# Two expert stages of a decoder step: one tile's weighted sum moved to TensorE, and the convolution's loads moved ahead of the expert rows

## The chip, the cores and the metric

The program runs on one core of one Trainium2 chip. The metric is the device time of one execution in microseconds (us); before the change the median of three runs is 1717.96 us.

## The reference, cut to what matters

One step through two trunk layers serves 512 prompt tokens and 8 sample tokens, 1024 wide, in float32. Layer 0 is a mixer (window attention and mLSTM), layer 1 a Conformer convolution; each is followed by a hierarchical mixture of experts (32 experts, two per token), and a last RMSNorm ends the step. The change touches the end of each mixture, the norm that follows it, and the convolution's loads:

```python
for layer in range(DEPTH):
    h = rmsnorm(x, norm_mix[layer])
    ...
    x = x + y
    x = x + hier_moe(rmsnorm(x, norm_ffn[layer]), ...)
return rmsnorm(x, norm_final), ...

def hier_moe(...):
    ...
    yb = lax.map(expert_block, (xb, block_e)).reshape(n_slots, D)
    out = jnp.zeros((n_tok + 1, D)).at[slot_tok].add(yb * slot_w[:, None])[:n_tok]
```

So each token's row gets `x + w0 * y0 + w1 * y1`, where y0 and y1 are the rows that its two experts made.

## The kernel before, in words

The 520 tokens lie in `X` as five tiles: tiles 0 to 3 have 128 prompt tokens each, tile 4 (`TT`) has the 8 samples. The program is one mixer part, `moe_part(0)`, `conv_part()`, and `moe_part(1, final=True)`. Every part ends in a barrier of all engines (`part_ends`), so the convolution begins when the slowest engine is through with `moe_part(0)`.

In `moe_part` the 32 experts run one after the other. SyncE's queue (SP) loads each expert's three matrices, 2 MB each, into a ring of three slots (L1543); GpSimd (POOL) gathers an expert's token rows from DRAM and scatters its results into `y_rows` in DRAM; TensorE (PE) multiplies; ScalarE (ACT) and VectorE (DVE) evacuate. `last_out` (L1785) writes the scatters of the last three experts: it waits until DVE has copied the result (`y_made`), copies the list of rows, waits for that copy, then issues the scatter.

**The end of an expert stage.** SP waits for all scatters (`await_scatters`, L1778) and loads the rows back: for each tile two transfers, one per choice k, 512 KB each, into `comb(t, k)` (L1854); the samples' two are 32 KB each. DVE adds them to `X`: `summed(t)` is two `scalar_tensor_tensor` instructions (`combine`, L1508), each waiting for its own row transfer. ACT squares the tile with an accumulated sum (`tail_square`, L1513) and takes the root (`tail_root`, L1519); DVE inverts it (L2045) and scales the tile by it and by the gain. In layer 0 the scaling is `norm1.scale` (L227), PE turns the tile by eight transposes (`norm1.turn`, L241), ACT copies them out (`norm1.copies`, L218). In the last layer the scaled tile (L2051) goes to the output (`out_dma`, L455). Layer 0 sums the samples later, at the start of `conv_part`.

**What SP's queue holds around it in layer 0.** SP issues in program order. After the last expert's matrices come the next norm's gain and, once expert 30's gate and up matrices are used, the first half of the convolution's first weights (`load_w1(sp, 0, ...)`: two transfers of 2 MB, L1878). Then the ten row transfers, the convolution's state rows (two of 480 KB, L1865), after the first tile's sum the convolution's vectors (`w_dw` with 31 rows of 4 KB, three single rows, `b_pw1` with two; L1868 to L1871), and the second half of the first weights (again two of 2 MB). PE's last work of the part is to turn the vectors by eight small transposes (L1917); for this it waits until all five have landed. The first matrix product of the convolution is `glu(0)` (L2183).

The vectors wait for the first tile's sum because their place, `C["vrows"]`, lies in the part of the ring where that tile's rows land:

```python
C["vrows"] = C["y"].rearrange("p a b -> p (a b)")[:, 0:D]
```

Of the kernel before, what the change touches and what calls it, by code (L numbers as in the profile page):

```python
# [80 lines left out]
def build(nc, A, O):  # L81
# [5 lines left out]
    with ctx:  # L87
# [1393 lines left out]
        C["vrows"] = C["y"].rearrange("p a b -> p (a b)")[:, 0:D]  # L1481
# [29 lines left out]
        def tail_square(act, squares, t):  # L1511
            r = rows(t)
            nc.scalar.activation(HN1[0:r, t, :], X[0:r, t, :], ACT.Square, accum_out=SM[0:r, t:t + 1])  # L1513
            nc.scalar.activation(SM[:, 16 + t:17 + t], part[:, 0:1], ACT.Square).then_inc(squares, 1)
# [36 lines left out]
        class Pass:  # L1551
# [260 lines left out]
        def moe_part(layer, final=False):  # L1812
# [6 lines left out]
            END = {n: sem("end_" + n) for n in "gain_in squares roots made".split()}  # L1819
            tiles = range(NT if final else TT)  # L1820

# [6 lines left out]
            def moe_sp(sp, layer):  # L1828
# [17 lines left out]
                if not final:  # L1846
                    sp.wait_ge(main_pass.s["gate_done"], main_pass.at("gate_done", NE - 1, 0))
                    sp.wait_ge(main_pass.s["up_done"], main_pass.at("up_done", NE - 1, 0))
                    load_w1(sp, 0, w1a_in)
                main_pass.await_scatters(sp, 0)  # L1850
# [11 lines left out]
                else:  # L1862
                    st_conv = A["state_conv"][0]
                    for j in range(2):
                        sp.dma_start(C["strows"][0:4 * ROW0, j, :], st_conv[4 * j:4 * j + 4].rearrange("b k c -> (b k) c")).then_inc(st_in, 16)  # L1865
                    sp.wait_ge(RE["combined"], 1)
                    V_ = C["vrows"]
                    sp.dma_start(V_[0:CK, :], A["w_dw"][0]).then_inc(vec_in, 16)  # L1868
                    for i, n in enumerate(("b_dw", "ln_conv_g", "ln_conv_b")):
                        sp.dma_start(V_[CK + i:CK + i + 1, :], A[n]).then_inc(vec_in, 16)  # L1870
                    sp.dma_start(V_[CK + 3:CK + 5, :], A["b_pw1"][0].rearrange("(a d) -> a d", a=2)).then_inc(vec_in, 16)  # L1871
                    load_w1(sp, 1, w1b_in)
# [27 lines left out]
            def moe_pe(pe, layer):  # L1900
# [45 lines left out]
            def moe_dve(dve, layer):  # L1946
# [95 lines left out]
                def scaled(t):  # L2042
# [3 lines left out]
                    if not final:  # L2046
                        norm1.scale(dve, t)
                        return
# [540 lines left out]
```

## Time and profile before

| | |
|---|---|
| median of 3 runs | 1717.96 us (1712.19 to 1721.13) |
| the profiled execution | 1714.08 us; its span, first to last instruction, 1712.3 us |
| PE matmul busy | 1372.7 us, 80% of the span |
| DVE, ACT, POOL busy | 458.3, 343.0, 305.2 us |
| moved by DMA | 477.80 MB, 279 GB/s on average |
| mean granted clock of TensorE | 0.928 of full speed |

Times in the trace are us from the span's start. The mixer ends near 388, the experts of layer 0 run from there to 863, `glu(0)` starts at 899, the experts of layer 1 run from about 1207 to 1680, and the last instruction is at 1712. A row of the timeline gives start and duration, engine, line of the kernel, operation, output<-input, how many instructions were merged, and in brackets how long the engine had been idle and what ended that. SPq is the DMA queue of SyncE; the duration of a row of it is the time in which the queue issues, not the transfer. "To landing" is the time from issue until the transfer's semaphore is complete.

### The profile page before, as it was taken

The numbers are of one execution on the slowest core, as the hardware profiler recorded it, in microseconds if no ns is written. First come the engines' busy times: TensorE is split into PE (matmuls) and PEld (weight loads), VectorE is DVE, ScalarE is ACT, GpSimd is POOL, SyncE is SP. The second block draws the span as 40 slices with busy tenths as digits, with TensorE's granted clock in tenths as the row PEclk, the third lists the DMA queues.
The fourth block names the chain that finished last, engine by engine and source line by source line (L and its number), as shares of the span: only waits on it lengthen the run. The fifth ranks groups of instructions, "written<-read, shape, count | busy, mean of one in ns | idle before, by whom it ended". The sixth has DMA issues, their size and how long they took to land. (4 is left out here: it accounts for less than half of the span.)

```text
span 1712.3 us, 20946 instructions
## 1 busy us (share of the span) xinstructions
PE 1372.7 (80%) x7966; PEld 755.2 (44%) x7966; DVE 458.3 (27%) x994; ACT 343.0 (20%) x732; POOL 305.2 (18%) x403
## 2 busy tenths in 40 slices
PE   5999989939977777777739998686799877777771
PEld 3544555625544444444424444453455444444440
DVE  1066444241100100100034987224111000100004
ACT  3144323121100000000022544442111000000002
POOL 1110010111211111111106757000121111111110
PEclk9999868869999999999969999788899999999996
DMA  7810110489999999999983005003999999999994
GB/s 206 259 51 1 19 31 13 53 342 418 419 420 420 420 421 420 420 421 420 403 303 141 0 0 203 15 13 156 379 419 419 421 421 421 419 420 419 421 409 187
DMA packets 99154, 477.80 MB, mean 279 GB/s; under 512 B 25586, under 2 KB 28690, under 8 KB 49912
## 3 DMA queue, kind: packets, MB, share of 16 engines
q1 hardware_dynamic: 86040, 452.41, 65.5%
q0 software_dynamic: 13056, 24.62, 5.3%
q8 instruction: 35, 0.57, 0.1%
q14 instruction: 23, 0.19, 0.0%
HBM read 467.24 MB, written 28.27 MB: 289 GB/s over the span
## 5 line engine op out<-in xcount | busy, mean ns | idle before, releaser
L1618 PE MATMUL psum<-ring,arena 128*64 128x256 f32 x4096 | 472.0, 385 | 94.2 <-DMA ring<-in_w_expert_up 56.2
L1618 PEld LDWEIGHTS psum<-ring,arena 128*64 128x64 f32 x4096 | 293.9, 138 | 254.7 <-DMA ring<-in_w_expert_up 78.0
L1639 PE MATMUL psum<-ring,arena 128*64 128x512 f32 x1024 | 242.3, 615 | 77.4 <-issue 75.7
L1742 POOL COPY arena<-arena 128x1 int32 (+1 forms) x122 | 23.2, 190 | 841.3 <-DVE arena L1720 645.5
L1639 PEld LDWEIGHTS psum<-ring,arena 128*64 128x64 f32 x1024 | 80.5, 140 | 194.6 <-issue 190.9
L1720 DVE COPY arena<-psum 128x512 f32<-128x512 f32 x64 | 44.3, 691 | 329.7 <-PE psum L1639 329.7
L2183 PE MATMUL psum<-arena,ring 128*128 128x512 f32 x256 | 113.2, 601 | 1.5 <-PEq L121 1.5
L1711 DVE TENSOR_TENSOR arena<-psum,arena 128x256 f32<-128x256 f32 x64 | 27.2, 424 | 304.3 <-ACT arena L1683 304.3
L2426 DVE SCALAR_TENSOR_TENSOR psum<-arena,psum 128x512 f32<-128x512 f32 x136 | 102.8, 756 | 14.4 <-PE psum L2197 9.8
L1677 ACT ACTIVATE arena<-psum 128x512 f32<-128x512 f32 x64 | 38.2, 597 | 322.1 <-PE psum L1605 322.1
L2144 POOL TENSOR_TENSOR ring<-ring 128x512 f32<-128x512 f32 x72 | 91.6, 1273 | 37.9 <-ACT ring L2324 24.3
L1714 DVE TENSOR_TENSOR arena<-arena,psum 128x256 f32<-128x256 f32 x64 | 26.9, 421 | 237.1 <-PE psum L1618 237.1
L1687 ACT ACTIVATE arena<-psum 128x256 f32<-128x256 f32 x64 | 24.6, 384 | 309.9 <-PE psum L1627 309.9
L2183 PEld LDWEIGHTS psum<-arena,ring 128*128 128x128 f32 x256 | 49.3, 193 | 63.1 <-issue 63.1
L1752 POOL DMA_INDIRECT arena<-h_rows,arena x64 | 66.9, 1045 | 54.7 <-POOL arena L1742 54.7
L1683 ACT ACTIVATE arena<-psum 128x256 f32<-128x256 f32 x64 | 24.6, 384 | 251.4 <-PE psum L1618 251.4
L1749 POOL DMA_INDIRECT y_rows<-arena x58 | 59.4, 1025 | 51.2 <-POOL arena L1742 51.2
L798 PE MATMUL psum<-ring 128*128 128x512 f32 x128 | 64.1, 659 | 0.7 <-ACT ring L889 0.7
L1605 PE MATMUL psum<-keep,arena 128*128 128x128 f32 x256 | 48.6, 313 | 19.1 <-DMA arena<-h_rows,arena 19.1
L2324 ACT ACTIVATE ring<-arena 128x512 f32<-128x512 f32 x80 | 55.3, 717 | 34.3 <-POOL ring L2144 33.5
L2282 PE MATMUL psum<-ring 128*128 128x512 f32 x128 | 59.8, 628 | 0.0
L593 PE MATMUL psum<-ring,arena 128*128 128x512 f32 x128 | 56.7, 593 | 0.0
(408 smaller groups left out, 1242.9 us busy)
## 6 DMA issues: line engine op xcount, KB each, us to landing
ring<-in_w_expert_gate SPq DMA_DIRECT2D x64, 2048.0 KB, 34.3
ring<-in_w_expert_up SPq DMA_DIRECT2D x64, 2048.0 KB, 34.5
ring<-in_w_expert_down SPq DMA_DIRECT2D x64, 2048.0 KB, 34.5
ring<-in_w_pw SPq DMA_DIRECT2D x4, 2048.0 KB, 25.1
ring<-y_rows SPq DMA_DIRECT2D x16, 512.0 KB, 6.9
ring<-in_w_in_mix SPq DMA_DIRECT2D x3, 2048.0 KB, 42.3
ring<-in_w_out_mix SPq DMA_DIRECT2D x1, 4096.0 KB, 18.7
ring<-in_w_pw SPq DMA_DIRECT2D x1, 4096.0 KB, 12.8
```

The costliest lines, as they stand in the source:

```text
L593: last = nc.tensor.matmul(P_, HT[:, k, t * 128:(t + 1) * 128], WN[:, k, 136 + w * 512:648 + w * 512], start=first, stop=end)
L798: last = nc.tensor.matmul(P[:, 4 + hf, :], mix(k)[:, t * 128:(t + 1) * 128], WO[:, k, hf * 512:(hf + 1) * 512], start=(k == 0), stop=(k == ...
L1605: last = nc.tensor.transpose(P[:, 0, c * 128:(c + 1) * 128], xk[:, c, :], ident)
L1618: last = nc.tensor.matmul(P[q * CAP:(q + 1) * CAP, bank, 0:HF], Q["xt"][:, c, h, :], w[:, h, c, q * HF:(q + 1) * HF], start=(h == 0 and c ...
L1639: last = nc.tensor.matmul(P[q * CAP:(q + 1) * CAP, 4, :], Q["hidt"][:, c, h, :], ring(u)[2][:, h, c, q * HB:(q + 1) * HB], start=(h == 0 a ...
L1749: pool.indirect_dma_start(out=y_half, out_offset=off, in_=Q["yb"][:, u, :], in_offset=None, bounds_check=2 * YROWS - 1, oob_is_err=False). ...
L1752: pool.indirect_dma_start(out=Q["xg"][:, u, :], out_offset=None, in_=h_half, in_offset=off, bounds_check=2 * TOK - 1, oob_is_err=False).th ...
L2144: G.tensor_tensor(acc, old, C["term"][:, m % 3, :], ALU.add).then_inc(F["term_used"], 2 if j == 1 else 1)
L2183: last = nc.tensor.matmul(P[:, 2 * (c % 2) + g, :], w, HT[:, k, 0:NP_], start=(k == 0), stop=(k == KT - 1))
L2282: last = nc.tensor.matmul(P[:, 4 + hf, :], C["y"][:, k, cols(t)], W2[:, k, hf * 512:(hf + 1) * 512], start=(k == 0), stop=(k == CT - 1))
L2324: nc.scalar.activation(C["term"][:, m % 3, :], C["ext"][:, c, at:at + NP_], ACT.Copy, scale=tap(c, at)).then_inc(F["term_made"], 1)
L2426: link(V.scalar_tensor_tensor(out=y, in0=C["ext"][:, c, j:j + NP_], scalar=tap(c, j), in1=y, op0=ALU.mult, op1=ALU.add))
```

## The change

It has four parts.

1. **SP's order in layer 0.** The state rows, the vectors and the second half of the first weights are issued ahead of the ten row transfers. The state rows and vectors wait until expert 29's down product is done, the second weights until expert 30's down product and expert 31's gate product are. `C["vrows"]` moves to a place that is free by then.
2. **One tile's sum by TensorE.** Tile 2, and in the last layer also the samples, are summed in PSUM: identity times `X`, plus two diagonal matrices (`WDIAG`, the weights of k=0 and k=1) times the rows, six matmuls of 512 columns for a tile. DVE builds the diagonals ahead of the experts. ACT squares from PSUM, and in layer 0 first copies the sum back to `X`. In the last layer DVE scales from PSUM.
3. **DVE's order.** Both first tiles are summed, then both are scaled, then tile 3 is summed, and the other tiles are scaled.
4. **`last_out`.** The list of rows is copied before the wait for `y_made`, and not after it.

```diff
-        C["vrows"] = C["y"].rearrange("p a b -> p (a b)")[:, 0:D]
+        C["vrows"] = C["prod"].rearrange("p a b c -> p (a b c)")[:, 0:D]
...
+        WDIAG = view(AR, 7 * D, 2, 2, 128)
...
-        def tail_square(act, squares, t):
+        def tail_square(act, squares, t, bank=None):
             r = rows(t)
-            nc.scalar.activation(HN1[0:r, t, :], X[0:r, t, :], ACT.Square, accum_out=SM[0:r, t:t + 1])
+            if bank is None:
+                nc.scalar.activation(HN1[0:r, t, :], X[0:r, t, :], ACT.Square, accum_out=SM[0:r, t:t + 1])
+            else:
+                nc.scalar.activation(halved(HN1[0:r, t, :]), P[0:r, bank:bank + 2, :], ACT.Square, accum_out=SM[0:r, t:t + 1])
...
             def last_out(self, pool, e, before):
                 u = e % 3
                 w = SLOTW[:, 3 + u:4 + u]
-                pool.wait_ge(self.s["y_made"], self.at("y_made", e + 1, before))
+                pool.wait_ge(self.s[f"scattered{u}"], self.at(f"scattered{u}", 16 * (e // 3), before))
                 meet(pool)
                 nc.gpsimd.tensor_copy(w.bitcast(i32), SLOTS[:, 1, e:e + 1]).then_inc(self.s["row_copied"], 1)
                 pool.wait_ge(self.s["row_copied"], self.at("row_copied", NE + e + 1, before))
+                pool.wait_ge(self.s["y_made"], self.at("y_made", e + 1, before))
                 meet(pool)
                 pool.indirect_dma_start(out=y_half, ...
...
+            PE_SUMS = [2, TT] if final else [2]
+            bank_of = lambda t: 4 + 2 * PE_SUMS.index(t)
+            by_dve = [t for t in tiles if t not in PE_SUMS]
...
                     load_w1(sp, 0, w1a_in)
+                    sp.wait_ge(main_pass.s["y_done"], main_pass.at("y_done", NE - 2, 0))
+                    st_conv = A["state_conv"][0]
+                    for j in range(2):
+                        sp.dma_start(C["strows"][0:4 * ROW0, j, :], ...).then_inc(st_in, 16)
+                    V_ = C["vrows"]
+                    sp.dma_start(V_[0:CK, :], A["w_dw"][0]).then_inc(vec_in, 16)
+                    ...
+                    sp.wait_ge(main_pass.s["y_done"], main_pass.at("y_done", NE - 1, 0))
+                    sp.wait_ge(main_pass.s["gate_done"], main_pass.at("gate_done", NE, 0))
+                    load_w1(sp, 1, w1b_in)
                 main_pass.await_scatters(sp, 0)
                 for t in range(NT):
                     for k in range(2):
...
-                else:
-                    ...
-                    sp.wait_ge(RE["combined"], 1)
-                    ...
-                    load_w1(sp, 1, w1b_in)
...
+                def total(t):
+                    i, r, b = PE_SUMS.index(t), rows(t), bank_of(t)
+                    pe.wait_ge(END["diag"], 1)
+                    wait_rows(pe, t, 0)
+                    for n, (w, src) in enumerate(((ident, X[:, t, :]), (WDIAG[:, i, 0, :], comb(t, 0)), (WDIAG[:, i, 1, :], comb(t, 1)))):
+                        if n == 2:
+                            wait_rows(pe, t, 1)
+                        for hf in range(2):
+                            last = nc.tensor.matmul(P[0:r, b + hf, :], w[0:r, 0:r], src[0:r, hf * 512:(hf + 1) * 512], start=(n == 0), stop=(n == 2))
+                    last.then_inc(END["pe_sums"], 1)
+
                 if not final:
-                    for t in tiles:
+                    norm1.turn(pe, 0)
+                for t in PE_SUMS:
+                    total(t)
+                if not final:
+                    for t in range(1, TT):
                         norm1.turn(pe, t)
                     pe.wait_ge(vec_in, 16 * 5)
...
                 def square(t):
-                    act.wait_ge(RE["combined"], t + 1)
+                    if t in PE_SUMS:
+                        act.wait_ge(END["pe_sums"], PE_SUMS.index(t) + 1)
+                        if not final:
+                            nc.scalar.activation(halved(X[:, t, :]), P[:, bank_of(t):bank_of(t) + 2, :], ACT.Copy)
+                        tail_square(act, END["squares"], t, bank_of(t))
+                        return
+                    act.wait_ge(RE["combined"], by_dve.index(t) + 1)
                     tail_square(act, END["squares"], t)
...
+                for i, t in enumerate(PE_SUMS):
+                    r = rows(t)
+                    for k in range(2):
+                        last = V.tensor_scalar(WDIAG[0:r, i, k, 0:r], ident[0:r, 0:r], m5[0:r, 8 + k, t:t + 1], None, ALU.mult)
+                last.then_inc(END["diag"], 1)
                 main_pass.dve(dve, 0)
...
                 summed(0)
-                for t in tiles:
-                    if t + 1 in tiles:
-                        summed(t + 1)
+                summed(1)
+                scaled(0)
+                scaled(1)
+                summed(3)
+                for t in tiles[2:]:
                     scaled(t)
```

**Order on SP's queue, end of layer 0, before.** `in_w_pw` are the convolution's first weights, `y_rows` the expert rows, `in_state_conv` the state rows, and the five between are the vectors.

```order
L1878 DMA ring<-in_w_pw 128x8x512 x2
L1854 DMA ring<-y_rows 128x1024 x8
L1854 DMA ring<-y_rows 8x1024 x2
L1865 DMA ring<-in_state_conv 120x1024 x2
L1868 DMA ring<-in_w_dw 31x1024
L1870 DMA ring<-in_b_dw 1x1024
L1870 DMA ring<-in_ln_conv_g 1x1024
L1870 DMA ring<-in_ln_conv_b 1x1024
L1871 DMA ring<-in_b_pw 2x1024
L1878 DMA ring<-in_w_pw 128x8x512 x2
```

The same place in the changed kernel:

```order
L1891 DMA ring<-in_w_pw 128x8x512 x2
L1865 DMA ring<-in_state_conv 120x1024 x2
L1867 DMA ring<-in_w_dw 31x1024
L1869 DMA ring<-in_b_dw 1x1024
L1869 DMA ring<-in_ln_conv_g 1x1024
L1869 DMA ring<-in_ln_conv_b 1x1024
L1870 DMA ring<-in_b_pw 2x1024
L1891 DMA ring<-in_w_pw 128x8x512 x2
L1878 DMA ring<-y_rows 128x1024 x8
L1878 DMA ring<-y_rows 8x1024 x2
```

The ten row transfers went from second place to last: nine transfers now stand between the first weights and the rows.

**Order on PE, end of layer 0, in the changed kernel** (before, the 32 transposes stood in one row and no row summed). L241 is `norm1.turn`, eight transposes a tile; L1934 is the sum of tile 2; L1946 turns the vectors; L2230 is `glu(0)`.

```order
L241 MATMUL psum<-keep,ring 128x128 x8
L1934 MATMUL psum<-x,keep 128x512 x2
L1934 MATMUL psum<-ring,arena 128x512 x4
L241 MATMUL psum<-keep,ring 128x128 x24
L1946 MATMUL psum<-keep,ring 128x36 x8
L2117 UNCONDITIONAL_BRANCH
L2217 UNCONDITIONAL_BRANCH
L2230 MATMUL psum<-arena,ring 128x512 x16
```

The six matmuls of the sum stand behind the turn of tile 0 and ahead of those of tiles 1 to 3.

**Order on DVE, end of the last layer, before.** L1508 is `combine`, L2045 the inverse of the root, L2051 the scaling into the output's tile.

```order
L1508 SCALAR_TENSOR_TENSOR x<-ring,arena,x 128x1024 x4
L2045 RECIPROCAL small<-small 128x1
L2051 SCALAR_TENSOR_TENSOR x<-x,small,arena 128x1024
L1508 SCALAR_TENSOR_TENSOR x<-ring,arena,x 128x1024 x2
L2045 RECIPROCAL small<-small 128x1
L2051 SCALAR_TENSOR_TENSOR x<-x,small,arena 128x1024
L1508 SCALAR_TENSOR_TENSOR x<-ring,arena,x 128x1024 x2
L2045 RECIPROCAL small<-small 128x1
L2051 SCALAR_TENSOR_TENSOR x<-x,small,arena 128x1024
L1508 SCALAR_TENSOR_TENSOR x<-ring,arena,x 8x1024 x2
...
```

The same place in the changed kernel (L2096 scales from `X`, L2091 from PSUM):

```order
L1508 SCALAR_TENSOR_TENSOR x<-ring,arena,x 128x1024 x4
L2085 RECIPROCAL small<-small 128x1
L2096 SCALAR_TENSOR_TENSOR x<-x,small,arena 128x1024
L2085 RECIPROCAL small<-small 128x1
L2096 SCALAR_TENSOR_TENSOR x<-x,small,arena 128x1024
L1508 SCALAR_TENSOR_TENSOR x<-ring,arena,x 128x1024 x2
L2085 RECIPROCAL small<-small 128x1
L2091 SCALAR_TENSOR_TENSOR x<-psum,small,arena 128x1024
L2085 RECIPROCAL small<-small 128x1
L2096 SCALAR_TENSOR_TENSOR x<-x,small,arena 128x1024
L2085 RECIPROCAL small<-small 8x1
L2091 SCALAR_TENSOR_TENSOR x<-psum,small,arena 8x1024
```

Six `combine` instructions are left of ten; the scalings stay five, two of them from PSUM.

## Rows read from the trace of the kernel before

**Rows 1.** The page's first line.

```profile
span 1712.3 us, 20946 instructions
```

**Rows 2.** Timeline of the end of layer 0, all engines.

```profile
874.07 2.62 DVE L1508 SCALAR_TENSOR_TENSOR x<-ring,arena,x 128x1024 f32<-128x1024 f32 x2 [10.65 <-DMA ring<-y_rows]
...
876.72 1.06 ACT L1513 ACTIVATE ring<-x 128x1024 f32<-128x1024 f32 x1 [12.75 <-DVE x L1508]
...
878.00 0.29 ACT L1519 ACTIVATE small<-small 128x1 f32<-128x1 f32 x1
...
881.40 1.97 PE L241 MATMUL psum<-keep,ring 128*128 128x128 f32 x8 [18.71 <-DVE ring L227]
882.55 0.60 ACT L218 ACTIVATE arena<-psum 128x512 f32<-128x512 f32 x1 [0.99 <-PE psum L241]
...
889.60 1.28 DVE L227 SCALAR_TENSOR_TENSOR ring<-x,small,arena 128x1024 f32<-128x1024 f32 x1
...
896.59 1.06 PE L1917 MATMUL psum<-keep,ring 36*128 36x36 f32 x8 [3.67 <-DMA ring<-in_b_pw]
...
899.11 6.09 PE L2183 MATMUL psum<-arena,ring 128*128 128x512 f32 x9 [1.46 <-PEq L121]
```

**Rows 3.** First weights (L1878), both transfers of the first half: issue start, time to landing.

```profile
L1878 SPq DMA_DIRECT2D ring<-in_w_pw x2: 372/7725/15078, 841.0 to 841.4; - x2
...
DMA to landing us min/median/max: 22.7/26.6/30.5
```

**Rows 4.** The same of the second half.

```profile
L1878 SPq DMA_DIRECT2D ring<-in_w_pw x2: 405/6164/11924, 878.7 to 879.1; - x2
...
DMA to landing us min/median/max: 19.6/23.5/27.5
```

**Rows 5.** The last of tiles 0 to 3's eight row transfers (tile 3, k=1).

```profile
L1854 SPq DMA_DIRECT2D ring<-y_rows x1: 658/658/658, 874.0 to 874.0; - x1
...
DMA to landing us min/median/max: 10.8/10.8/10.8
```

**Rows 6.** The state rows' two transfers.

```profile
L1865 SPq DMA_DIRECT2D ring<-in_state_conv x2: 345/378/410, 875.7 to 876.1; - x2
...
DMA to landing us min/median/max: 11.3/12.4/13.6
```

**Rows 7.** Stretches: busy time of PE, PEld, DVE, ACT, POOL; then granted clock, DMA share, GB/s.

```profile
850.00:858.00 8.00, 6.41 (x42) 2.97 (x38) 0.63 (x2) 0.00 (x0) 0.00 (x0) 1.00 0.78 306
...
864.00:872.00 8.00, 0.00 (x0) 0.00 (x0) 0.00 (x0) 0.00 (x0) 0.98 (x1) 0.60 0.37 135
872.00:882.00 10.00, 0.60 (x3) 0.60 (x4) 7.15 (x7) 3.08 (x8) 0.00 (x0) 0.50 1.01 381
```

**Rows 8.** Timeline of PE's weight loads in the first matmuls of `glu(0)`.

```profile
900.95 0.34 PEld L2183 LDWEIGHTS psum<-arena,ring 128*128 128x128 f32 x1 [0.52 <-issue]
901.80 0.34 PEld L2183 LDWEIGHTS psum<-arena,ring 128*128 128x128 f32 x1 [0.52 <-issue]
...
903.32 0.19 PEld L2183 LDWEIGHTS psum<-arena,ring 128*128 128x128 f32 x1 [0.33 <-issue]
903.75 0.19 PEld L2183 LDWEIGHTS psum<-arena,ring 128*128 128x128 f32 x1 [0.24 <-issue]
```

**Rows 9.** Timeline of the end of the last layer, all engines.

```profile
1681.19 0.18 POOL L1790 COPY arena<-arena 128x1 int32<-128x1 int32 x1 [2.79 <-DVE arena L1720]
...
1682.24 0.98 POOL L1793 DMA_INDIRECT y_rows<-arena  x1 [0.87 <-POOL arena L1790]
...
1688.82 1.28 DVE L1508 SCALAR_TENSOR_TENSOR x<-ring,arena,x 128x1024 f32<-128x1024 f32 x1 [7.80 <-DMA ring<-y_rows]
...
1707.82 1.27 DVE L2051 SCALAR_TENSOR_TENSOR x<-x,small,arena 8x1024 f32<-8x1024 f32 x1
```

**Rows 10.** Row transfers of the last layer (L1854), time to landing of the first, middle, last.

```profile
DMA to landing us min/median/max: 3.5/6.7/9.6
```

**Rows 11.** Timeline of DVE at the start of layer 1's experts.

```profile
1215.52 0.42 DVE L1711 TENSOR_TENSOR arena<-psum,arena 128x256 f32<-128x256 f32 x1 [14.85 <-ACT arena L1683]
```

More of the change, by code:

```diff
@@ L1509, in combine, with halved @@
                                                   op0=ALU.mult, op1=ALU.add)
-        def tail_square(act, squares, t):
+        WDIAG = view(AR, 7 * D, 2, 2, 128)
+        def halved(v):
+            return v.rearrange("p (h d) -> p h d", h=2)
+        def tail_square(act, squares, t, bank=None):
             r = rows(t)
-            nc.scalar.activation(HN1[0:r, t, :], X[0:r, t, :], ACT.Square, accum_out=SM[0:r, t:t + 1])
+            if bank is None:
+                nc.scalar.activation(HN1[0:r, t, :], X[0:r, t, :], ACT.Square, accum_out=SM[0:r, t:t + 1])
+            else:
+                nc.scalar.activation(halved(HN1[0:r, t, :]), P[0:r, bank:bank + 2, :], ACT.Square, accum_out=SM[0:r, t:t + 1])
             nc.scalar.activation(SM[:, 16 + t:17 + t], part[:, 0:1], ACT.Square).then_inc(squares, 1)
@@ L1818, in moe_part @@
             y_in = [[sem(f"y_in{t}_{k}") for k in range(2)] for t in range(TT)]
-            END = {n: sem("end_" + n) for n in "gain_in squares roots made".split()}
+            END = {n: sem("end_" + n) for n in "gain_in squares roots made diag pe_sums".split()}
             tiles = range(NT if final else TT)
+            PE_SUMS = [2, TT] if final else [2]
+            bank_of = lambda t: 4 + 2 * PE_SUMS.index(t)
+            by_dve = [t for t in tiles if t not in PE_SUMS]
             def wait_rows(dve, t, k):
@@ L1849, in moe_sp @@
                     load_w1(sp, 0, w1a_in)
+                    sp.wait_ge(main_pass.s["y_done"], main_pass.at("y_done", NE - 2, 0))
+                    st_conv = A["state_conv"][0]
+                    for j in range(2):
+                        sp.dma_start(C["strows"][0:4 * ROW0, j, :], st_conv[4 * j:4 * j + 4].rearrange("b k c -> (b k) c")).then_inc(st_in, 16)
+                    V_ = C["vrows"]
+                    sp.dma_start(V_[0:CK, :], A["w_dw"][0]).then_inc(vec_in, 16)
+                    for i, n in enumerate(("b_dw", "ln_conv_g", "ln_conv_b")):
+                        sp.dma_start(V_[CK + i:CK + i + 1, :], A[n]).then_inc(vec_in, 16)
+                    sp.dma_start(V_[CK + 3:CK + 5, :], A["b_pw1"][0].rearrange("(a d) -> a d", a=2)).then_inc(vec_in, 16)
+                    sp.wait_ge(main_pass.s["y_done"], main_pass.at("y_done", NE - 1, 0))
+                    sp.wait_ge(main_pass.s["gate_done"], main_pass.at("gate_done", NE, 0))
+                    load_w1(sp, 1, w1b_in)
                 main_pass.await_scatters(sp, 0)
@@ L1861, in moe_sp @@
                     sp.wait_ge(out_pool, stores["pool"])
-                else:
-                    st_conv = A["state_conv"][0]
-                    for j in range(2):
-                        sp.dma_start(C["strows"][0:4 * ROW0, j, :], st_conv[4 * j:4 * j + 4].rearrange("b k c -> (b k) c")).then_inc(st_in, 16)
-                    sp.wait_ge(RE["combined"], 1)
[L1867 to L1871, printed above, removed]
-                    load_w1(sp, 1, w1b_in)
             def load_w1(sp, hf, done):
@@ L1916, in moe_pe @@
                     for c in range(CT):
-                        nc.tensor.transpose(P[:, 4, c * NV:(c + 1) * NV], C["vrows"][0:NV, c * 128:(c + 1) * 128], ident[0:NV, 0:NV])
+                        nc.tensor.transpose(P[:, 6, c * NV:(c + 1) * NV], C["vrows"][0:NV, c * 128:(c + 1) * 128], ident[0:NV, 0:NV])
             def moe_act(act, layer):
@@ L2048, in scaled @@
                         return
+                    if t in PE_SUMS:
+                        b = bank_of(t)
+                        V.scalar_tensor_tensor(out=halved(X[0:r, t, :]), in0=P[0:r, b:b + 2, :], scalar=SM[0:r, 32 + t:33 + t], in1=halved(GAIN[0:r, :]),
+                                               op0=ALU.mult, op1=ALU.mult).then_inc(END["made"], 1)
+                        return
                     if t == 0:
@@ L2393, in _ @@
                     link.n = dve_links[0]
-                    V.tensor_copy(vec, P[:, 4, 0:CT * NV].rearrange("p (c v) -> p c v", c=CT)).then_inc(F["vec_copied"], 1)
+                    V.tensor_copy(vec, P[:, 6, 0:CT * NV].rearrange("p (c v) -> p c v", c=CT)).then_inc(F["vec_copied"], 1)
                     dve.wait_ge(samples_in, 32)
```

## The prediction, made before the changed kernel ran

> **What bounds the kernel now.** I read the page first: the span is 1712.3 us [rows 1]; the profiled execution took 1714.08, so 1.8 lie around the span, and it is 3.9 below the median of 1717.96. The sum below is made against this execution, and what it finds is then added to the median. Then I read the timeline at the two ends of expert stages, since only these change, and there which wait ends last.
>
> In layer 0 the reader should see four times in the timeline [rows 2]. The first row transfer lands at 874.07 (DVE's idle time ends there). The last of tile 3's lands at 874.0 + 10.8 = 884.8 [rows 5]. DVE's last scaling ends at 889.60 + 1.28 = 890.9. But PE then sits idle for 3.67 us until 896.59, until the vectors have landed; 1.06 us of transposes and 1.46 us of barrier later `glu(0)` starts, at 899.11. So the vectors set the end of this stage, by 3.7 us over DVE's chain, which without them would have let `glu(0)` start at 895.4. In the last layer nothing but DVE's chain counts: from the first row at 1688.82 to the end of the last scaling at 1707.82 + 1.27 = 1709.1 [rows 9], 20.3 us, and then 3.2 us until the output has left.
>
> **Part 1: SP's order.** Ahead of the rows now stand two state transfers (0.98 MB), five vector transfers (36 rows of 4 KB, 0.15 MB) and the second weights (4.19 MB), 5.32 MB together. Transfers on this queue land in the order of issue: the first weights at 841.4 + 30.5 = 871.9 [rows 3], the first row at 874.07, the last at 884.8, the states at 876.1 + 13.6 = 889.7 [rows 6], the vectors just before 896.59, the second weights at 879.1 + 27.5 = 906.6 [rows 4]. So the rows will wait.
>
> How long, from below: at the 381 GB/s of 872 to 882 us the 5.32 MB take 14.0 us. From 864 to 872 the engines were used to a share of 0.37 only [rows 7], so 0.63 x 8 = 5.0 us of it falls into a hole that exists today. The first row then lands 9.0 us later, at 883.1. From above: all that now goes ahead took from 884.8 to 906.6, 21.8 us; with no hole filled the first row lands at 874.1 + 21.8 = 895.9. Between the two I take **890**. The reason is the vectors: they landed 6.9 us after the states, though 0.15 MB at 381 GB/s takes 0.4; if the rows pay these 6.5 us too, 883.1 becomes 889.6.
>
> The Trainium skill has a rule that speaks against this change here: its page "DMA: Bandwidth & Descriptors", section "Why a DMA increments its semaphore by 16 and not by 1", says that a transfer runs on the largest number of engines up to 16 that divides its outermost count, so one of 31 rows runs on one engine, while one of 128 rows needs all 16. By it and the page's 27 GiB/s an engine (an estimate: 127 KB, 4.4 us) every row transfer would wait for that one engine, and the first row would land near 888; spread over 16 engines it would be 883.5. The 6.9 us agree in direction; no run yet shows the vectors alone.
>
> **Part 2: the chain behind the rows in layer 0.** Count from the landing L of the first row, the eight landing over 10.7 us as now. DVE: four sums at 1.31 end at L + 5.9, held by the rows; the first scaling (0.15 + 1.28) ends at 7.35, and PE turns tile 0 (1.97) until 9.4. Only now come the six matmuls of tile 2's sum, though its rows have landed at 7.6. TensorE has idled before and its granted clock is 0.50 [rows 7], the lower level of 1.2 GHz; there matmuls of 512 columns follow each other by 901.80 - 900.95 = 0.85 us, at 2.4 GHz by 0.43. In `glu(0)` the clock rose 4.2 us after its start [rows 8]. Six at 0.85 end at 14.5, with a rise half way at 13; I take 13.7. ACT, which does the tiles in order, copies the sum back (1.06, as a square from SBUF: 14.8), squares and takes the root (876.72 to 878.29, 1.57: 16.4), copies out tile 1's turn (2 x 0.60: 17.6), squares tile 3 (19.2). DVE scales tile 3 (20.7), PE turns it (1.97, or 1 at the full clock) and the vectors (1.06 or 0.5), the barrier takes 1.46: `glu(0)` starts at **L + 24.5**, between 24 and 25.5. Today's chain is 895.4 - 874.1 = 21.3, so the sum by TensorE is no gain here: two DVE instructions of 2.6 us are saved, but tile 3's square now queues behind tile 2's sum, copy and square.
>
> 890 + 24.5 = 914.5 against 899.1: **+15.4 us**. That the vectors no longer come last is in this sum: the 3.7 us that they cost go, the rows' 16 us come in.
>
> **Part 3: the last layer.** No weights stand ahead of the rows here; they land over 9.6 us [rows 10], 1.37 apart. DVE's chain loses four sums of 1.28. From the first row: four sums until 5.5, scalings of tiles 0 and 1 until 8.6, tile 3's sums until 11.2. PE's six matmuls start when tile 2's first row transfer lands (5.5) and at 0.85 end at 10.6; the samples' six need 2.6 us at the higher clock or 5.1 at the lower and end at 13.2 or 15.7. ACT's squares: tile 2 until 12.2, tile 3 until 13.8, samples until 15.4 or 17.3. DVE's last scaling ends at 16.9 or 18.8 instead of 20.3. I take the first, since PE has worked for 5 us by then: -3.4. The scatter: today the copy of its list and the wait behind it fill 1681.19 to 1682.24, 1.05 us, after `y_made` [rows 9]. At least the copy's 0.18 goes, at most all; part of the gap will be the scatter's own start, so I take 0.6. Together **-4.0 us**, between -1.7 and -4.5.
>
> **What costs nothing.** The diagonals are two and four small DVE instructions ahead of each expert stage; DVE idles 14.85 us there until the first gate is done [rows 11]; uncovered they would cost under 2 us. The earlier scatter in layer 0: SP is still issuing the second weights then (12.3 us of issue today [rows 4]), so the rows don't gain. The second weights themselves: `glu(4)` reads them some 50 us into the convolution, so early or at 906.6 is the same.
>
> **Sum:** +15.4 - 4.0 = +11.4, 1725.5 against the profiled execution; against the median, **1729**. With the ends of each term: 883.1 + 24 and -4.5 give +3.5, 895.9 + 25.5 and -1.7 give +20.6, so this case's own range is 1721 to 1738.
>
> **Rivals.**
> *The hole takes more of the weights (not slower).* From 850 to 858 the engines were used to 0.78 [rows 7], another 1.8 us. If the states and weights fill that too, L = 883.1 - 1.8 = 881.3, `glu(0)` at 905.3, +6.2 - 4.5 = +1.7: 1720. For it: the hole is real, and it is what the new order aims at. Against it: SP was blocked in issuing the first weights until 856.5 (15.1 us [rows 3]), so nothing new could be queued in these 8 us. It decides at L = 878.6 to 879, where both ends cancel; below 887 the change can't be told from none.
> *All of it in line.* No hole is filled, because the engine that ends last has none: it carried the first weights until 871.9. Then L = 895.9, `glu(0)` at 920.4, +21.3 - 4.0 = +17.3: 1735. For it: the 8 us between the two first weights' landings (863.7, 871.9) show that engines differ. Against: part of the 21.8 us fell together with the convolution's start and its own transfers.
> *The rows pass the weights.* If the engines took the rows side by side with the weights, L would stay near 873.5, `glu(0)` at 898: -1.1 - 4.0 = -5.1, 1713. Against it stands the order of landing above.
>
> **How the numbers follow.** A measurement of this kernel can tell about 0.5%, 8.6 us, from no change: the bounds are 1709.4 and 1726.5. Forecast 0.52, of which 0.40 lie above 1726.5 and 0.12 (L below 887) within; the hole 0.25 (0.23 within, 0.02 faster); all in line 0.15, slower; the rows pass 0.08 (0.06 within, 0.02 faster). That makes faster 0.04, same 0.41, slower 0.55. The range of 1715 to 1738 leaves out the rows that pass (0.08), and about 0.1 at the far ends of the others.
>
> **What would show it.** In the new profile: in layer 0 the DVE's wait for `y_rows` ends near 890 instead of 874, with the DMA engines busy from 864 on without a hole; PE no longer waits for `b_pw`; `glu(0)` starts 24 to 25 us behind the first row. In the last layer the last scaling ends 17 us behind the first row, and PE's sums show the lower clock first. The forecast is wrong if the first row of layer 0 lands before 883, if `glu(0)` starts before 907, or if the last layer's end is not 2 to 4.5 us shorter.

## The result, and the profile after

The changed kernel takes **1743.49 us** (median of 6 runs, 1737.55 to 1747.17) against 1719.22 us for the kernel before (6 runs, 1712.19 to 1721.13): 24.3 us more, a ratio of **1.0151** (95% interval 1.0132 to 1.0171). That is slower, as forecast, but beyond the upper end of the range, 1738. The profiled execution took 1742.52 us. Of the ten runs of `e1` below, one took 2085.56 us at a granted clock of 0.64; its time and ratio are those of the other nine. The page's first line, against [rows 1]:

```profile
span 1740.7 us, 21018 instructions
```

The timeline of the changed kernel at the end of layer 0, all engines and SP's queue, answers to [rows 2] (a row is start and duration in us, engine, line, operation, merged count, and in brackets the idle time before it and what ended that):

```profile
841.09 15.53 SPq L1891 DMA_DIRECT2D ring<-in_w_pw  x2
...
856.67 6.95 SPq L1865 DMA_DIRECT2D ring<-in_state_conv  x2
...
863.97 3.95 SPq L1869 DMA_DIRECT2D ring<-in_b_dw  x1
...
869.11 10.23 SPq L1891 DMA_DIRECT2D ring<-in_w_pw  x2
879.46 12.97 SPq L1878 DMA_DIRECT2D ring<-y_rows  x10
895.88 2.64 DVE L1508 SCALAR_TENSOR_TENSOR x<-ring,arena,x 128x1024 f32<-128x1024 f32 x2 [32.44 <-DMA ring<-y_rows]
...
905.07 2.99 PE L1934 MATMUL psum<-x,keep 128*128 128x512 f32 x4
...
907.89 3.60 PE L1934 MATMUL psum<-ring,arena 128*128 128x512 f32 x8
...
911.53 1.02 ACT L1965 ACTIVATE x<-psum 128x1024 f32<-128x1024 f32 x1 [5.62 <-PE psum L1934]
...
914.01 0.16 DVE L2085 RECIPROCAL small<-small 128x1 f32<-128x1 f32 x1 [6.52 <-ACT small L1527]
...
917.97 1.97 PE L241 MATMUL psum<-keep,ring 128*128 128x128 f32 x8 [1.33 <-DVE ring L227]
...
922.39 8.06 PE L2230 MATMUL psum<-arena,ring 128*128 128x512 f32 x12 [1.46 <-PEq L121]
```

Before, SP issued the rows here:

```profile
870.43 5.23 SPq L1854 DMA_DIRECT2D ring<-y_rows  x10
```

Four readings. The first weights are issued as early as before (841.1), but the first row lands at 895.88 and not at 874.07: +21.8 us. SP's queue takes 6.95 us to issue the two state transfers and 3.95 us for one row of 4 KB (`b_dw`, right behind the 31 rows of `w_dw`), so the second weights are queued only at 869.1 and the rows at 879.5. That is 9.0 us later than before; the other 12.8 us lie between the issue of the first row and its landing, 16.4 us instead of 3.6. Tile 2's sum is **twelve** matmuls in the trace, not six, and ends at 907.89 + 3.60 = 911.5; ACT waits 5.62 us for it and DVE, behind ACT, 6.52. And `glu(0)` starts at 922.39, 26.5 us behind the first row where it was 25.0.

The stretches of the same time, in the columns of [rows 7], show that the first stretch moves more (236 GB/s instead of 135) but still isn't full, and that the second moves 243 GB/s instead of 381. The last row is a part of the second: shortly before SP gets to issue the rows there is a new hole.

```profile
864.00:872.00 8.00, 0.00 (x0) 0.00 (x0) 0.00 (x0) 0.00 (x0) 0.98 (x1) 0.65 0.78 236
872.00:882.00 10.00, 0.00 (x0) 0.00 (x0) 0.00 (x0) 0.00 (x0) 0.00 (x0) 0.50 0.87 243
882.00:890.00 8.00, 0.00 (x0) 0.00 (x0) 0.00 (x0) 0.00 (x0) 0.00 (x0) 0.50 1.01 360
...
878.00:880.00 2.00, 0.00 (x0) 0.00 (x0) 0.00 (x0) 0.00 (x0) 0.00 (x0) 0.50 0.30 112
```

The timeline of the changed kernel's last layer, all engines, answers to [rows 9]:

```profile
1705.40 0.69 DVE L1728 COPY arena<-psum 128x512 f32<-128x512 f32 x1 [4.24 <-PE psum L1647]
...
1706.94 0.98 POOL L1802 DMA_INDIRECT y_rows<-arena  x1 [3.73 <-DVE arena L1728]
1710.46 5.42 SPq L1878 DMA_DIRECT2D ring<-y_rows  x10
1714.06 1.28 DVE L1508 SCALAR_TENSOR_TENSOR x<-ring,arena,x 128x1024 f32<-128x1024 f32 x1 [7.96 <-DMA ring<-y_rows]
...
1720.21 3.38 PE L1934 MATMUL psum<-x,keep 128*128 128x512 f32 x4 [14.84 <-DMA ring<-y_rows]
...
1723.42 3.60 PE L1934 MATMUL psum<-ring,arena 128*128 128x512 f32 x8
...
1726.95 1.88 PE L1934 MATMUL psum<-x,keep 8*8 8x512 f32 x4
...
1728.67 5.80 PE L1934 MATMUL psum<-ring,arena 8*8 8x512 f32 x8
...
1734.50 1.01 ACT L1521 ACTIVATE ring<-psum 8x1024 f32<-8x1024 f32 x1 [4.45 <-PE psum L1934]
...
1736.25 1.27 DVE L2091 SCALAR_TENSOR_TENSOR x<-psum,small,arena 8x1024 f32<-8x1024 f32 x1
```

The last scaling ends at 1737.52, 23.5 us behind the first row; before it was 20.3. Now the samples' sum comes last: twelve matmuls again, 7.5 us from 1726.95 to 1734.47. The stretches show why so long, in the columns of [rows 7]:

```profile
1727.00:1730.00 3.00, 3.00 (x9) 0.55 (x9) 1.34 (x2) 2.88 (x8) 0.00 (x0) 0.98 0.00 0
1730.00:1734.50 4.50, 4.46 (x6) 0.53 (x4) 1.53 (x3) 0.05 (x1) 0.00 (x0) 0.50 0.58 233
```

At 1730.0 the granted clock falls from 0.98 to 0.50, the lower level of 1.2 GHz, though PE is busy throughout.

Where the 28.4 us between the two spans lie: first row of layer 0 +21.8; from there to `glu(0)` +1.5; from there to the first row of the last layer +2.0 (874.07 to 899.11 to 1688.82 before, 895.88 to 922.39 to 1714.06 after); from there to the last scaling +3.2. The cause of the 2.0 us stays open: this stretch takes 791.0 to 792.6 us in all eight kernels here that load something ahead of the rows, sum by TensorE in layer 0, or both, and 788.6 to 790.4 in the other four.

### The profile page after: what moved, and what is told of

It is laid out like the page before. It is cut to its first block and busy times, and to the rows that moved or that the text cites. A ratio compares the mean times of both kernels' runs of the same rounds, so it can differ in the third digit from the quotient of the medians.

```text
span 1740.7 us, 21018 instructions
## 1 busy us (share of the span) xinstructions
PE 1395.4 (80%) x8002; PEld 764.5 (44%) x8002; DVE 452.4 (26%) x994; ACT 343.2 (20%) x733; POOL 305.3 (18%) x403
## 5 line engine op out<-in xcount | busy, mean ns | idle before, releaser
L2230 PE MATMUL psum<-arena,ring 128*128 128x512 f32 x256 | 114.8, 608 | 1.5 <-PEq L121 1.5
L2473 DVE SCALAR_TENSOR_TENSOR psum<-arena,psum 128x512 f32<-128x512 f32 x136 | 102.8, 756 | 17.4 <-PE psum L2244 12.8
L2191 POOL TENSOR_TENSOR ring<-ring 128x512 f32<-128x512 f32 x72 | 91.6, 1273 | 40.1 <-ACT ring L2371 30.6
L2230 PEld LDWEIGHTS psum<-arena,ring 128*128 128x128 f32 x256 | 50.0, 196 | 64.6 <-issue 64.6
## 6 DMA issues: line engine op xcount, KB each, us to landing
ring<-in_w_out_mix SPq DMA_DIRECT2D x1, 4096.0 KB, 18.8
```

What stands on the lines that cost most here:

```text
L2191: G.tensor_tensor(acc, old, C["term"][:, m % 3, :], ALU.add).then_inc(F["term_used"], 2 if j == 1 else 1)
L2230: last = nc.tensor.matmul(P[:, 2 * (c % 2) + g, :], w, HT[:, k, 0:NP_], start=(k == 0), stop=(k == KT - 1))
L2473: link(V.scalar_tensor_tensor(out=y, in0=C["ext"][:, c, j:j + NP_], scalar=tap(c, j), in1=y, op0=ALU.mult, op1=ALU.add))
```

## The experiments

Two theories had to be separated. **Q**: the time is the order of SP's queue in layer 0; the sums by TensorE only change the ends by a few us. **Rival S**: the sums by TensorE, with DVE's new order, are the larger part. A second pair followed: **V**, one transfer of 31 rows holds one engine and everything behind it, against the plain volume of what stands ahead. In each run the first row is counted from the issue of the first weights, 33.1 us in the kernel before (841.01 to 874.07) and 54.8 in the changed one. Each kernel has one trace, but this count repeats well: the five with the rows first give 32.4 to 33.2 us, the three with the changed order 54.4 to 54.8.

### Rows first again, and the order alone

`e1_rows_first` is the changed kernel with the rows first again (the vectors keep their new place and don't wait for the first sum); `e2_order_alone` is the kernel before with part 1 alone.

```diff
  e1:
-                    sp.wait_ge(main_pass.s["y_done"], main_pass.at("y_done", NE - 2, 0))
-                    ...
-                    load_w1(sp, 1, w1b_in)
                 main_pass.await_scatters(sp, 0)
...
+                else:
+                    ...
+                    load_w1(sp, 1, w1b_in)
```

> Changed kernel, only SP's order put back: rows, then states, vectors, second weights (vectors no longer wait for the first tile's sum). Theory Q (the queue's order is the loss in layer 0): the first row lands at 874 to 876 instead of 895.9, the convolution's first matmul starts near 901 instead of 922.4, the time falls by some 21 us to within 0.4% of the kernel before. Rival S (TensorE's sum and the longer chain are the loss): the first row comes early too, but the first matmul stays 10 us or more above 899, and at least 10 us of loss remain.

> Kernel before, only SP's order changed (states, vectors and second weights ahead of the rows); all sums by DVE. Q: first row near 896, first matmul of the convolution 21 to 22 us behind it, near 917.5, the time 18 us (1.0%) above before. S: less than 5 us above before.

Measured: `e1` 1721.24 us, ratio 1.0031 (1.0012 to 1.0051); `e2` 1732.16 us, ratio 1.0096 (1.0060 to 1.0132). First row and `glu(0)` in the timeline of `e1`, then of `e2`, there with the issue of the first weights:

```profile
874.46 2.63 DVE L1508 SCALAR_TENSOR_TENSOR x<-ring,arena,x 128x1024 f32<-128x1024 f32 x2 [10.44 <-DMA ring<-y_rows]
...
901.11 16.80 PE L2228 MATMUL psum<-arena,ring 128*128 128x512 f32 x32 [1.46 <-PEq L121]
```

```profile
844.14 15.53 SPq L1879 DMA_DIRECT2D ring<-in_w_pw  x2
...
898.69 2.64 DVE L1508 SCALAR_TENSOR_TENSOR x<-ring,arena,x 128x1024 f32<-128x1024 f32 x2 [32.23 <-DMA ring<-y_rows]
...
919.91 15.67 PE L2184 MATMUL psum<-arena,ring 128*128 128x512 f32 x32 [1.48 <-PEq L121]
```

Q holds. With the rows first the first row is back at 33.2 us and four fifths of the loss are gone; with the order alone it lands at 54.6. The chain behind the rows is 26.7 us with TensorE's sum and DVE's new order, and 21.2 without. So the two together (no run takes them apart) cost 5.4 us of chain here, of which the change gives 3.8 back by not waiting for the vectors (25.0 before). In the last layer `e1` takes 23.1 us from the first row to the last scaling, near the changed kernel's 23.5, and `e2` 20.0. The two excesses, 0.31% and 0.96%, add to less than the change's 1.51%, but within the intervals.

### Weights behind the rows; vectors cut; vectors alone

`e3` moves only the second weights back behind the rows. `e5` is `e3` with `w_dw` sent as two transfers. `e6` is `e3` with the states behind the rows too, so that only the vectors stand ahead.

```diff
  e3:
-                    sp.wait_ge(main_pass.s["y_done"], main_pass.at("y_done", NE - 1, 0))
-                    sp.wait_ge(main_pass.s["gate_done"], main_pass.at("gate_done", NE, 0))
-                    load_w1(sp, 1, w1b_in)
...
+                else:
+                    load_w1(sp, 1, w1b_in)
  e5, also:
-                    sp.dma_start(V_[0:CK, :], A["w_dw"][0]).then_inc(vec_in, 16)
+                    sp.dma_start(V_[0:16, :], A["w_dw"][0][0:16, :]).then_inc(vec_in, 16)
+                    sp.dma_start(V_[16:CK, :], A["w_dw"][0][16:CK, :]).then_inc(vec_in, 16)
  e6, against e3:
-                    st_conv = A["state_conv"][0]
-                    ...
...
                 else:
+                    st_conv = A["state_conv"][0]
+                    ...
                     load_w1(sp, 1, w1b_in)
```

> Changed kernel, but the second weights (4.2 MB) go behind the rows; states and vectors (1.1 MB) stay ahead. If it is the bytes: 1.1 MB at 381 GB/s is 3 us, the first row lands at 877 to 879, the first matmul at 904 to 905, about 17 us less than the changed kernel. If states and vectors block SP's issue and single engines (SP issued them until 869 and the states landed late): first row at 882 to 886, first matmul at 909 to 912, about 11 to 13 us less.

> As e3_weights_behind (states and vectors ahead of the rows, second weights behind), but the transfer of 31 vector rows is cut into one of 16 rows and one of 15. There the first row came 45.8 us after the issue of the first weights, against 33.1 with the rows first, though 1.1 MB are only 3 us. Theory V (the 31 rows go through one engine, which all others wait for): 39 to 41 us, some 5 to 6 less, and the time 5 to 6 us below e3. Theory T (the state rows are the slow ones): 44 us or more, no change of the time.

> As e3_weights_behind, but the state rows go behind the rows too: only the five vector transfers (0.15 MB, uncut) stay ahead. V: the first row 38 to 40 us after the issue of the first weights (33.1 with nothing ahead, 45.8 with states and vectors). T: 33.5 to 35 us.

Measured: `e3` 1733.97 us, 1.0098 (1.0063 to 1.0132); `e5` 1725.25 us, 1.0057 (1.0037 to 1.0077); `e6` 1727.15 us, 1.0067 (1.0045 to 1.0088). SP's queue and the first row in the timeline of `e3`, then of `e5`, then of `e6`:

```profile
842.39 15.53 SPq L1890 DMA_DIRECT2D ring<-in_w_pw  x2
...
865.54 3.55 SPq L1869 DMA_DIRECT2D ring<-in_b_dw  x1
...
872.67 10.11 SPq L1875 DMA_DIRECT2D ring<-y_rows  x10
...
888.22 5.20 DVE L1508 SCALAR_TENSOR_TENSOR x<-ring,arena,x 128x1024 f32<-128x1024 f32 x4 [23.38 <-DMA ring<-y_rows]
```

```profile
837.83 15.52 SPq L1891 DMA_DIRECT2D ring<-in_w_pw  x2
...
863.32 0.25 SPq L1870 DMA_DIRECT2D ring<-in_b_dw  x1
...
868.30 4.68 SPq L1876 DMA_DIRECT2D ring<-y_rows  x10
...
875.59 5.19 DVE L1508 SCALAR_TENSOR_TENSOR x<-ring,arena,x 128x1024 f32<-128x1024 f32 x4 [15.29 <-DMA ring<-y_rows]
```

```profile
840.38 15.67 SPq L1890 DMA_DIRECT2D ring<-in_w_pw  x2
...
880.43 2.65 DVE L1508 SCALAR_TENSOR_TENSOR x<-ring,arena,x 128x1024 f32<-128x1024 f32 x2 [17.13 <-DMA ring<-y_rows]
```

The first row comes 45.8, 37.8 and 40.1 us after the first weights' issue. So 1.13 MB of states and vectors cost 12.7 us, the 0.15 MB of vectors alone 7.0, and the cut takes 8.0 away: the cut and the vectors alone come out as V has it, and the cut by more, where T expected no change. Both expectations for `e3` itself were too low: its first row lands at 888.2.

`b_dw` needs 3.55 us of SP's queue behind the uncut transfer and 0.25 behind the cut one. But SP's issuing is not what delays the first row in these three runs: the rows are issued 30.3, 30.5 and 29.5 us after the first weights, and 29.4 in the kernel before. Nearly all of the delay lies between the issue of the first row and its landing: 15.6, 7.3 and 10.5 us instead of 3.6.

That one engine holds the 31 rows can be counted in the trace of the kernel before, packet by packet. Once the state rows have landed (889.7), the only packets of 4 KB left are the vectors'. From 890 to 895 us four of them move in each microsecond and take 0.26 us each, which is the full time of one engine out of sixteen. The others move the 2 KB packets of the second weights.

### The cut in the changed kernel itself

`e9` is the changed kernel with that same cut (the diff of `e5`'s cut, above) and nothing else.

> The changed kernel with w_dw sent as two transfers of 16 and 15 rows, everything else as changed: states, vectors and second weights still ahead of the rows. Theory V (the one transfer of 31 rows holds one engine, and every row transfer behind it needs that engine): the 8 us that the cut gave without the second weights come back here too; the first row lands 46 to 48 us after the first weights are issued (54.8 in the changed kernel, about 33 with the rows first), ratio to before near 1.010. Rival F (the second weights fill the other engines while that one is late, so that 4.2 MB set the time whatever the vectors do): 53 to 55 us, ratio near 1.015.

Measured: 1739.93 us, 1.0125 (1.0096 to 1.0154), which can't be told from the change's 1.0151. The trace says more:

```profile
844.26 15.53 SPq L1892 DMA_DIRECT2D ring<-in_w_pw  x2
...
878.49 13.04 SPq L1879 DMA_DIRECT2D ring<-y_rows  x10
895.01 2.65 DVE L1508 SCALAR_TENSOR_TENSOR x<-ring,arena,x 128x1024 f32<-128x1024 f32 x2 [28.32 <-DMA ring<-y_rows]
```

The first row lands 50.8 us after the issue of the first weights. That lies between the two expectations, so the uncut transfer costs 4.0 us here and not 8. The 4.0 us lie in SP's queue: the rows are issued 34.2 us after the first weights instead of 38.4, and from there to the landing it is 16.5 us, as in the changed kernel (16.4). That the second weights fill the rest of the uncut transfer's wait would explain the other 4; no run isolates it.

The packets show the engine that lags. In the changed kernel most packets from 887 to 894 us are the rows' 4 KB. But 88 packets of 2 KB, the second weights, still come among them, 12 to 14 a microsecond at 0.085 us each: 7.5 us of work in 7 us, one engine's full time. The last ends at 894.1, and the first row lands 1.8 us later. `e2` and `e4`, which have the same uncut order, show the same tail. In `e9` there are 266 packets of 2 KB from 887 to 894 us, 22.9 us of work and so several engines', and they thin out to 2 in the last microsecond.

The stretches of `e9` that lie as far behind the first weights' issue as the three of the changed kernel above:

```profile
867.17:875.17 8.00, 0.00 (x0) 0.00 (x0) 0.00 (x0) 0.09 (x1) 0.98 (x1) 0.67 0.99 277
875.17:885.17 10.00, 0.00 (x0) 0.00 (x0) 0.00 (x0) 0.00 (x0) 0.00 (x0) 0.50 1.05 294
885.17:893.17 8.00, 0.00 (x0) 0.00 (x0) 0.00 (x0) 0.00 (x0) 0.00 (x0) 0.50 1.03 387
```

Now there is no hole at all (share 0.99 and 1.05), and still the rate is 277 and 294 GB/s. The 5.32 MB cost 50.8 - 33.1 = 17.7 us, as if they moved at 300 GB/s.

### The last layer: samples by DVE

`e4` is the changed kernel with tile 2 alone summed by TensorE and the samples by DVE behind tile 3.

```diff
-            PE_SUMS = [2, TT] if final else [2]
+            PE_SUMS = [2]
...
                 summed(3)
+                if final:
+                    summed(TT)
```

> Changed kernel, but in the last layer the samples are summed by DVE again (tile 2 stays with TensorE). If the samples' twelve matmuls at the lower clock are the last layer's loss: the last scaling ends 19 to 20 us behind the first row instead of 23.5, the time falls by 4 us (0.2%). If tile 2's sum is the loss, it stays at 22 us or more.

Measured: 1737.94 us, 1.0142 (1.0105 to 1.0179): the time can't be told from the change's. Its trace can. First row and last scaling in the timeline of `e4`'s last layer:

```profile
1709.51 2.61 DVE L1508 SCALAR_TENSOR_TENSOR x<-ring,arena,x 128x1024 f32<-128x1024 f32 x2 [7.92 <-DMA ring<-y_rows]
...
1727.08 1.27 DVE L2096 SCALAR_TENSOR_TENSOR x<-x,small,arena 8x1024 f32<-8x1024 f32 x1
```

From the first row to the end of the last scaling it takes 18.8 us, against 23.5 in the changed kernel and 20.3 before. So the samples' sum by TensorE costs 4.6 us in these two traces. That tile 2's sum by TensorE gains 1.5 is not shown: `e7` below, with the same sums in the last layer, takes 19.8, and `e2`, with all sums by DVE, 20.0.

### A version that beats both, and what in it does so

`e7` is the changed kernel with the rows first, then the vectors (cut), the states and the second weights; in layer 0 all sums by DVE in the old order; in the last layer tile 2 by TensorE and the samples by DVE. `e10` is the kernel before with only the vectors' part of it: their new place, cut, ahead of the states, without the wait for the first sum.

```diff
  e7, against the changed kernel (SP's order beside it):
-            PE_SUMS = [2, TT] if final else [2]
+            PE_SUMS = [2] if final else []
...
-                summed(1)
-                ...
+                if final:
+                    ...
+                else:
+                    for t in tiles:
+                        if t + 1 in tiles:
+                            summed(t + 1)
+                        scaled(t)
  e10, against the kernel before:
-                    ...
-                    sp.wait_ge(RE["combined"], 1)
                     V_ = C["vrows"]
-                    sp.dma_start(V_[0:CK, :], A["w_dw"][0]).then_inc(vec_in, 16)
+                    sp.dma_start(V_[0:16, :], A["w_dw"][0][0:16, :]).then_inc(vec_in, 16)
+                    sp.dma_start(V_[16:CK, :], A["w_dw"][0][16:CK, :]).then_inc(vec_in, 16)
                     ...
+                    st_conv = A["state_conv"][0]
+                    ...
                     load_w1(sp, 1, w1b_in)
```

> Rows first, then the vectors (31 rows cut into 16 and 15), then states and second weights; layer 0 sums all tiles by DVE in the old order; in the last layer only tile 2 by TensorE. The vectors land before DVE's chain ends, so the convolution's first matmul starts 21.3 us behind the first row, at 895 to 896 instead of 899.1 before (-3.5); the last scaling ends 19 us behind the first row instead of 20.3 (-1.5): 5 us (0.3%) below before. Rival: something else ends last (states that now land late): no difference from before.

> The kernel before with one thing changed: behind the rows come first the vectors (their new place, w_dw as two transfers, no wait for the first sum), then the states, then the second weights. No sum by TensorE, DVE's old order, the old last_out. Theory: the 3.7 us for which TensorE waited for the vectors are all that layer 0 had to give: glu(0) 21 to 21.5 us after the first row instead of 25.0, ratio 0.997 to 0.998. Rival: what made the best version faster is the last layer's sum by TensorE as much as the vectors, so that this one stands at 0.999 or above; if it comes to 0.996, the sum by TensorE gave nothing.

Measured: `e7` **1710.66 us** (1705.06 to 1714.04, 8 runs), 0.9961 (0.9945 to 0.9978); `e10` 1715.34 us (7 runs), 0.9965 (0.9940 to 0.9990). The end of layer 0 in the timeline of `e7`:

```profile
869.98 1.28 DVE L1508 SCALAR_TENSOR_TENSOR x<-ring,arena,x 128x1024 f32<-128x1024 f32 x1 [10.28 <-DMA ring<-y_rows]
...
888.80 0.75 PE L1945 MATMUL psum<-keep,ring 36*128 36x36 f32 x8
...
891.00 13.97 PE L2237 MATMUL psum<-arena,ring 128*128 128x512 f32 x32 [1.46 <-PEq L121]
```

PE no longer waits for the vectors, and `glu(0)` starts 21.0 us behind the first row (25.0 before). The vectors alone (`e10`) give as much as `e7` within the intervals, so that the last layer's sum by TensorE (19.8 us in `e7`, 20.3 before) is no gain that these times show. The vectors' part was expected at 0.997 to 0.998. In `e10`'s trace `glu(0)` starts 23.4 us behind the first row, later than expected: there the rows themselves came further apart, the last at 892.16, and DVE waited for them.

### A miss: keeping TensorE's clock up

`e8` is `e7` with 20 matmuls of no use ahead of the turns in layer 0 and two behind each, 16 in the last layer, to hold the clock at its upper level.

```diff
+                def warm(n):
+                    for _ in range(n):
+                        nc.tensor.matmul(P[:, 7, :], ident, KC[:, 0:512], start=True, stop=True)
+                warm(16 if final else 20)
...
+                        warm(2)
```

> e7_best with matmuls that nobody reads (identity times a constant, 20 in layer 0 and 16 in the last while PE waits for the rows, and 2 after each turned tile). If the lower clock at the ends of the stages costs, the turns take 1.0 instead of 2.0 us, the convolution's first 32 matmuls 13.8 instead of 16 us, tile 2's sum in the last layer 5.1 instead of 7: 3 to 4 us below e7. If the clock does not follow such matmuls, or they stand in the way of the turns: equal to e7 or above.

Measured: 1729.01 us, 1.0074 (1.0052 to 1.0096). PE's timeline in layer 0 of `e8`:

```profile
872.56 19.15 PE L1938 MATMUL psum<-keep 128*128 128x512 f32 x40 [10.73 <-issue]
...
891.55 1.04 PE L241 MATMUL psum<-keep,ring 128*128 128x128 f32 x8
```

The clock did rise (a turn took 1.04 us instead of 1.97), but 20 matmuls were 40 in the trace, began 10.73 us after the last product and filled PE until 891.5; the turns stood behind them. In the last layer 16 were 32, and tile 2's sum stood behind them. There were too many and they began too late, so the run says nothing on a well-placed filling.

## Why the prediction was wrong, point by point

**What bounds the kernel: right.** `e7` and `e10` show that the vectors did hold the end of layer 0: without that wait the chain is 21.0 us, as [rows 2] had it (21.3).

**Part 1, the first row at 890: the direction right, the value at its upper bound, 895.9.** Measured 895.88. The step that failed is the lower end: 5.32 MB at 381 GB/s, with 5.0 us of them in the hole, was to cost 9.0 us. With the vectors cut and no hole left (`e9`) it cost 17.7, since the engines were busy at 277 to 294 GB/s; a rate of one stretch was carried over to other transfers. The vectors' price was the smaller error: I put 6.5 us on them, which `e6` bears out alone (7.0), but in the changed order they cost 4.0. Added to the too small 9.0 it gave 889.6; `e9` splits the measured delay into 17.7 + 4.0 = 21.7.

The rival "all of it in line", which I gave 0.15, had the time right, but in part by luck. It let no hole be filled. The changed kernel did fill a part (236 GB/s instead of 135 from 864 to 872 us) and lost more than that behind it (243 instead of 381 from 872 to 882). Its argument, that the engine which ends last has no hole, is borne out for the end of the transfers, where one engine worked alone on the second weights until 894.1. And I used SP's blocked issue only against the rival that gave less time: it also kept the second weights out of the queue until 869.1, inside the hole.

The Trainium skill's page "DMA: Bandwidth & Descriptors", section "Why a DMA increments its semaphore by 16 and not by 1", names a reason for the slow vectors: a transfer of 31 rows runs on one engine, one of 16 on 16. `e5` agrees (8.0 us gone by cutting 31 into 16 and 15). The estimate that I drew from that page for one engine, 4.4 us, is near what the cut gives with the second weights behind the vectors (4.0, `e9`), and too low without them (7.0 and 8.0). An estimate from the 0.26 us a packet counted above comes nearer to those: 31 x 0.26 = 8.1 us.

**Part 2, the chain at L + 24.5: 26.5.** The step that failed is "six at 0.85". The spacing of 0.85 and 0.43 us in [rows 8] is that of the trace's records, and a float32 matmul of 512 columns is two of them; the order listing has sixteen for `glu(0)` where the trace counts 32. Twelve took 6.4 us (905.07 to 911.5) instead of 4.3. So the sum ended 1.9 us late, of which 1.3 were left at the end of DVE's last scaling (22.0 us behind the first row, 20.7 forecast). The other 0.7 came at the end: the last turn and the vectors ran at the lower clock (1.97 and 1.06 us), where 24.5 took a value between the two levels. ACT's queue went as written. That the sum by TensorE is no gain in layer 0 was right: with DVE's new order it costs 5.4 us (`e1` against `e2`).

**Part 3, the last layer, -4.0: it was +3.2.** The same step failed twice over, and here it turned the sign. Tile 2's sum took 6.8 us (1720.21 to 1727.02) instead of 5.1, and the samples' 7.5 instead of 2.6: twice as many records, and a clock that fell under them where I had it stay up "since PE has worked for 5 us by then". With the samples left to DVE the layer takes 18.8 us (`e4`) and 19.8 (`e7`) against 20.3 before, so that at most 1.5 us of the forecast 3.4 are there. The scatter's 0.6 came to nothing: from DVE's copy to the scatter it is 1.54 us instead of 1.91 (1680.33 to 1682.24 before), but to the issue of the rows 5.06 instead of 5.00.

**What costs nothing: right.** The diagonals are done at 1228.3 and DVE then idles 12.66 us in place of 14.85 [rows 11]. The second weights land 12 us earlier than before (894.6 instead of 906.6), and the stretch behind `glu(0)` is no shorter for it.

**The range.** It ended at 1738 because this case's own ends added to +20.6. The first row came at its end, the chain 1.0 us beyond its own (26.5 against 25.5), the last layer 4.9 beyond (+3.2 against -1.7), and 2.0 us came between the ends of the two layers, which I had at zero and whose cause stays open. The chain and the last layer share a root, the halved matmul count, so their ends weren't independent.

## What to carry to other kernels

Before a load is moved ahead of a critical one, price it by what the same bytes took behind it (21.8 us here, of which 17.7 remained with the cut), not by the fastest stretch of the trace and not by an idle share: a hole takes only what has been issued by then, and a queue that is blocked in issuing comes late. A small transfer whose row count leaves most engines out belongs behind the critical rows, or is cut: 31 rows into 16 and 15 took 8.0 us off the path, and 4.0 where 4.2 MB stood between them and the rows. Multiply a spacing of matmul records only by a count of records, which for float32 products was twice the program's.

## What the runs showed of the hardware that was not expected

Busy DMA engines say little of the rate: at a share of 0.99 to 1.05 they moved 277 and 294 GB/s in two stretches of `e9` and 387 in the next. One engine that lags holds back a whole transfer: in the changed kernel the rows' 4 KB packets run from 886 us on at 59 to 93 a microsecond, a transfer has 128 of them, and yet the first lands at 895.88, just behind the last late packet (894.1). One row of 4 KB took 3.95 us of SP's queue to issue behind a transfer of 31 rows, and 0.25 behind the same rows in two (whose second then took 1.46 in `e5`); behind the uncut transfer in the kernel before, with less ahead of it in the queue, it took 0.77. TensorE's granted clock fell from 0.98 to 0.50 while the engine was busy without a pause, on matmuls of 8x8 weights; on those of 128x128 just before, it had risen.
